# Issuing the second prompt tile's load when the first has landed, in an 8-core decoder step

## The chip, the cores and the metric

The kernel runs on all 8 cores of one Trainium2 chip. Each core works on its own prompt sequence and its own 16 sample sequences; the cores exchange nothing. The metric is the device time in microseconds of the slowest core, as the median of several executions.

## What is computed

The reference is one inference step of a decoder with two trunk layers, run for a prompt group (8 sequences of 2048 positions) and a sample group (128 sequences of 8 new positions) with the same weights:

```
for l in range(DEPTH):                                   # DEPTH = 2, D_MODEL = 1024
    mod = silu(c) @ w_ada[l] + b_ada[l]                  # (B, 6 D): sh1, sc1, g1, sh2, sc2, g2
    h = rmsnorm(x, norm_mix[l]) * (1 + sc1) + sh1
    if l even: mix = concat(pool_mixer(h @ w_in0 ...), gated short conv) @ w_out0
    else:      mix = (u * spatial_gating(rmsnorm(v))) @ w_out1
    x = x + g1 * mix
    h = rmsnorm(x, norm_ffn[l]) * (1 + sc2) + sh2
    x = x + g2 * (gelu-gated, width-3 causal conv of h @ ffn_up[l]) @ ffn_down[l]
y = rmsnorm(x, norm_final)
```

The outputs are y of both groups and the carried states of the pooling, the convolutions and the gating. What matters for this change is the start: the first norm needs the sum of squares of every column of x, and the first modulated input h needs x, its root and the first 16 columns of mod.

## The kernel before

**Tiling.** A core's prompt x is kept feature-major as four tiles of 128 x 8 x 512 float32 (2 MB each): tiles 0 and 1 are stream A (`xa`, `xp_d[0]` and `xp_d[1]`), tiles 2 and 3 are stream B (`xb`). The 128 sample columns (16 sequences of 8) are `xs_t` (512 KB) and travel with stream A. The trunk is eight stages, m0A, m0B, f0A, f0B, m1A, m1B, f1A, f1B: mixer and feed-forward of each layer, for stream A and then for stream B. Each stage runs while norm and modulation of the next one are fed in between.

**Weights.** Weights stream in pieces of 512 KB (bfloat16 in SBUF; twice as much is read, as float32) through seven slots, `wsl`. GpSimd issues them on the software DMA queue, in the order that a planner (`Plan`) wrote out; `tick()` (L1866 is its `dma_start`) issues those whose slot has come free. The pieces of `w_ada` of layer 0 with number below 6 first wait for `x_in[0]`, the semaphore of tile 0, so no weight load is issued until tile 0 has landed. The first seven issues behind that wait are four pieces of `w_ada`, one of `w_in` and two more of `w_ada`; the pieces 6 and 7 of `w_ada` follow when slots 0 and 1 come free.

**The opening**, one function of that name for each engine:

- SyncE (L2212 on, all loads by the helper at L2187) issues the conditioning vectors `ct`, the parameters `par`, tile 0, tile 1 and the sample columns `xs` one behind the other. Then it waits for `mod_made` to be 4 (L2219), issues the pooling history `stp` (it lands in `R`) and the conv history, waits for `ha_made` and `hd_made`, and issues the two `xb` tiles. Its queue is the hardware DMA queue.
- ScalarE: silu of `ct`; wait for `x_in[0]`; eight squares of tile 0; wait for `xs_in`; squares of the samples; wait for `ob_full` and copy the root of tile 0 (`rstd`) out of PSUM; wait for `x_in[1]`; eight squares of tile 1; copy the roots of tile 1 and of the samples; then, for q of 0 to 3, half of the modulated rows `ha`.
- TensorE: `ada(0, 0)`, the sums over tile 0, `ada(0, 1)`, the spread of the roots of tile 0, sums of the samples and of tile 1, `ada(0, 2)`, the second spread, `ada(0, 3)`, then `ada(0, 4)` to `ada(0, 7)` with the first products of `w_in` (`open_k`) in between. Each `ada` waits for its piece of `w_ada`.
- VectorE: for each `ada` the addition of the bias into `mod` (and, for pieces 4 to 7, the norm's scale, which raises `mod_made`); `xb <- xa * rstd` for 16 rows; the other half of `ha`; then the samples' modulation. After that come the pooling differences of m0A, which need `stp`.
- GpSimd: constants, the weight issues, the power of -1/2 for the roots (L1874), and from m0A on copies such as the pooling history into `R` (L1870).

All matmuls stand at one line (L671, inside `gemm`), all activations at L1062, the two VectorE helpers at L1389 and L1392.

Of the kernel before, what the change touches and what calls it, by code (L numbers as in the profile page):

```python
# [351 lines left out]
def build_program():  # L352
# [75 lines left out]
    def sem(name):  # L428
        return es.enter_context(nc.semaphore(name))
# [10 lines left out]
    x_in = [sem(f"x_in{i}") for i in range(4)]  # L440
# [1742 lines left out]
    def sp_program(e):  # L2183
        fins = [0]

        def load(out, in_, done):
            e.dma_start(out=out, in_=in_).then_inc(done, 16)  # L2187
# [25 lines left out]
        def opening():  # L2213
            load(ct_ap, ct_d[:, :, :], ct_in)
            load(par_t[:, :], par_d[:, :], par_in)
            load(xa_t[:, 0, :, :], xp_d[0], x_in[0])
            load(xa_t[:, 1, :, :], xp_d[1], x_in[1])
            load(xs_t[:, :, :], xs_d[:, :, :], xs_in)
            e.wait_ge(mod_made, 4)  # L2219
            load(stp_ap, stp_d[:, :], stp_in)  # L2220
            load(hist_t[:, :, :, :], sts_d[:, :, :].rearrange("p (r c) w -> p r c w", c=2), sts_in)
            e.wait_ge(ha_made, 8)
            e.wait_ge(hd_made, 8)
            for ti in range(2):
                load(xb_t[:, ti, :, :], xp_d[2 + ti], x_in[2 + ti])
# [57 lines left out]
        def ending():  # L2283
# [5 lines left out]
            for hh in range(2):  # L2289
                e.wait_ge(xend_made, hh + 1)  # L2290
                store(yp_d[:, hh * 4:hh * 4 + 4, 1920:2048], o3[:, hh * 4:hh * 4 + 4, :], ysl_out)

        opening()
        mixer0("m0A", 0)
        hist_load(0, 0)
# [127 lines left out]
```

## Time and profile before

| what | us |
|---|---|
| median of the runs shown | 1528.03 (1527.17 to 1633.7) |
| the profiled execution, its own time | 1526.68 |
| its span, first to last instruction of the slowest core (core 1) | 1525.1 |
| spans of the eight cores | 1515.7 to 1525.1 |
| TensorE busy, core 1 | 1428.4 (94%) |
| VectorE busy, core 1 | 1037.2 (68%) |

The profile is of core 1. Times are counted from the start of its span; 1.6 us of the execution's own time lie outside the span. "To landing" is the time from the issue of a DMA to the last of its semaphore's increments. In the tables of stretches, the DMA share is the mean busy share of the core's 16 DMA engines, and the rate counts the bytes written into SBUF.

### The profile page before, as it was taken

Reading aid. Unit: us, or ns where it says so; the run is one execution under the profiler, and the core shown is the slowest. Engines: PE = TensorE matmul, PEld = TensorE weight load, DVE = VectorE, ACT = ScalarE, POOL = GpSimd, SP = SyncE. Lnnn points to the kernel's source line nnn. Section 1 sums busy time; section 2 is a strip of 40 time slices with the busy share of each in tenths; the row PEclk is TensorE's granted clock in tenths of the full one; section 3 lists DMA queues with packets and bytes.
Section 4 is the critical chain, followed back from the end, with each engine's and each line's share of the span. In section 5 each row is a group of like instructions: output and inputs, shape, how many; then the busy total and the mean of one; then the engine's idle time right before and its main releaser. Section 6 shows DMA issues by size and latency. Waiting matters only on the chain.

```text
span 1525.1 us, 27114 instructions; the slowest of 8 cores (1515.7 to 1525.1 us)
## 1 busy us (share of the span) xinstructions
PE 1428.4 (94%) x9294; PEld 749.6 (49%) x9294; DVE 1037.2 (68%) x1061; ACT 799.7 (52%) x978; POOL 339.4 (22%) x773
## 2 busy tenths in 40 slices
PE   1777997999999999999998999999999999999996
PEld 1444553455555544454456666545555544444444
DVE  1665566667679777758855533666858977867886
ACT  3354155557466546645545515546737764655453
POOL 2211121223233212222213002112223131212120
PEclk9998999999999999999999999999999999999998
DMA  9939638555559545546634733445444444445523
GB/s 213 214 92 165 102 65 139 102 101 105 91 90 164 102 68 97 86 81 106 105 70 70 140 53 61 74 83 95 81 81 80 86 77 73 79 70 126 137 44 111
DMA packets 62251, 151.71 MB, mean 99 GB/s; under 512 B 12962, under 2 KB 27938, under 8 KB 61604
## 3 DMA queue, kind: packets, MB, share of 16 engines
q0 software_dynamic: 33984, 120.34, 47.7%
q1 hardware_dynamic: 28132, 29.64, 6.3%
q8 instruction: 76, 1.25, 0.3%
q14 instruction: 59, 0.48, 0.1%
HBM read 252.42 MB, written 17.85 MB: 177 GB/s over the span
## 4 chain that ended last, share of the span: by engine, by line
PE 78%; DVE 7%; DMA 6%; ACT 4%; issue 4%; POOL 0%; DVEq 0%; ACTq 0%; SPq 0%; POOLq 0%
PE pp L671 72%; PE ps L671 6%; DMA wsl<-w_ada 4%; DVE Y L1389 3%; ACT Y L1062 2%; DVE R L1392 1%; ACT E L1062 1%; DVE Y L1392 1%; DMA xa<-xp 1%; ACT hb L1062 1%; DMA R<-stp 1%; ACT ha L1062 1%; DVE ha L1389 1%; DVE xb L1389 0%; DMA yp<-ha 0%
## 5 line engine op out<-in xcount | busy, mean ns | idle before, releaser
L1389 DVE SCALAR_TENSOR_TENSOR Y<-E,par_t,Y 128x1184 f32<-128x1184 f32 (+1 forms) x368 | 502.0, 1366 | 232.7 <-ACT Y L1062 177.4
L671 PE MATMUL pp<-ha,wsl 128*128 128x512 bf16 (+1 forms) x1840 | 427.5, 383 | 1.8 <-DVE xa L1389 1.0
L671 PE MATMUL pp<-R,wsl 128*128 128x512 bf16 (+2 forms) x1928 | 421.6, 375 | 0.6 <-DVE xb L1389 0.6
L671 PE MATMUL pp<-hb,wsl 128*128 128x512 bf16 x1792 | 405.1, 385 | 12.5 <-DVE xb L1389 8.0
L1062 ACT ACTIVATE E<-pp 128x1024 f32<-128x1024 f32 x192 | 196.4, 1023 | 304.7 <-PE pp L671 298.5
L671 PEld LDWEIGHTS pp<-R,wsl 128*128 128x128 bf16 x1928 | 185.2, 98 | 211.4 <-issue 1.1
L671 PEld LDWEIGHTS pp<-hb,wsl 128*128 128x128 bf16 x1792 | 175.9, 99 | 226.6 <-issue 27.2
L1062 ACT ACTIVATE Y<-E,par_t 128x1184 f32<-128x1184 f32 (+1 forms) x184 | 240.6, 1308 | 87.1 <-DVE E L1392 29.7
L671 PEld LDWEIGHTS pp<-ha,wsl 128*128 128x128 bf16 x1840 | 176.4, 99 | 193.7 <-issue 14.0
L1870 POOL COPY cffn<-E 128x2 f32<-128x2 f32 x176 | 92.5, 526 | 435.7 <-ACT E L1062 435.7
L1392 DVE TENSOR_TENSOR R<-Y 128x1184 bf16<-128x1184 f32 (+1 forms) x86 | 112.2, 1304 | 6.2 <-ACT Y L1062 5.3
L1062 ACT ACTIVATE Y<-Y 128x1184 f32<-128x1184 f32 (+1 forms) x88 | 97.9, 1112 | 17.3 <-DVE Y L1389 17.2
L1389 DVE SCALAR_TENSOR_TENSOR xa<-pp,mod,xa 128x1024 f32<-128x1024 f32 x64 | 79.8, 1278 | 31.7 <-PE pp L671 31.7
L1389 DVE SCALAR_TENSOR_TENSOR xb<-pp,mod,xb 128x1024 f32<-128x1024 f32 (+3 forms) x80 | 83.3, 1065 | 23.9 <-PE pp L671 23.9
L1062 ACT ACTIVATE Y<-pp 128x1024 f32<-128x1024 f32 x33 | 33.5, 1015 | 100.1 <-PE pp L671 70.3
L1866 POOL DMA_DIRECT2D wsl<-ffn_up x88 | 46.9, 533 | 173.7 <-PE pp L671 82.1
L671 PE MATMUL ps<-ha,wsl 128*128 128x128 bf16 x896 | 69.8, 223 | 2.6 <-DVE ha L1392 2.0
L671 PEld LDWEIGHTS ps<-ha,wsl 128*128 128x128 bf16 x896 | 59.5, 99 | 24.3 <-issue 3.6
L671 PE MATMUL ps<-sc_t,wsl 128*128 128x17 bf16 x768 | 26.9, 172 | 43.8 <-DMA wsl<-w_ada 43.5
L1062 ACT ACTIVATE E<-ps 128x128 f32<-128x128 f32 x92 | 24.4, 265 | 78.9 <-PE ps L671 73.0
L1062 ACT ACTIVATE hb<-xb 128x512 bf16<-128x512 f32 (+2 forms) x88 | 46.6, 581 | 25.5 <-DVE xb L1389 25.5
L671 PEld LDWEIGHTS ps<-sc_t,wsl 128*128 128x128 bf16 x768 | 26.0, 98 | 56.0 <-issue 49.4
(112 smaller groups left out, 998.1 us busy)
## 6 DMA issues: line engine op xcount, KB each, us to landing
wsl<-ffn_up POOLq DMA_DIRECT2D x88, 512.0 KB, 5.8
wsl<-w_ada POOLq DMA_DIRECT2D x48, 512.0 KB, 8.5
wsl<-ffn_down POOLq DMA_DIRECT2D x32, 448.0 KB, 5.1
wsl<-w_in POOLq DMA_DIRECT2D x16, 512.0 KB, 12.0
wsl<-w_out POOLq DMA_DIRECT2D x16, 512.0 KB, 6.8
wsl<-ffn_down POOLq DMA_DIRECT2D x16, 512.0 KB, 5.4
wsl<-w_uv POOLq DMA_DIRECT2D x16, 512.0 KB, 6.2
o_ffn_s<-E SPq DMA_DIRECT2D x88, 80.0 KB, 4.6
```

Source lines behind the costliest of these rows:

```text
L671: last = e.matmul(out, lhsT=l, rhs=r, start=start and i == 0, stop=stop and i == len(terms) - 1)
L1062: return e.activation(out=out, in_=in_, func=func, **kw)
L1389: return e.scalar_tensor_tensor(out=out, in0=in0, scalar=scalar, in1=in1, op0=op0, op1=op1)
L1392: return e.tensor_tensor(out=out, in0=in0, in1=in1, op=op)
L1866: e.dma_start(out=wsl[slot][:, 0:n], in_=src).then_inc(w_full[slot], 16)
L1870: return e.tensor_copy(out=out, in_=in_)
```

## The change

SyncE waits for the first tile's semaphore between the issue of the first tile and that of the second. Nothing else differs.

```
         def opening():
             load(ct_ap, ct_d[:, :, :], ct_in)
             load(par_t[:, :], par_d[:, :], par_in)
             load(xa_t[:, 0, :, :], xp_d[0], x_in[0])
+            e.wait_ge(x_in[0], 16)
             load(xa_t[:, 1, :, :], xp_d[1], x_in[1])
             load(xs_t[:, :, :], xs_d[:, :, :], xs_in)
             e.wait_ge(mod_made, 4)
```

## Rows read from the trace of the kernel before

**Rows 1.** The page: its first line, and the chain's shares of the span by line
```profile
span 1525.1 us, 27114 instructions; the slowest of 8 cores (1515.7 to 1525.1 us)
...
PE pp L671 72%; PE ps L671 6%; DMA wsl<-w_ada 4%; DVE Y L1389 3%; ACT Y L1062 2%; DVE R L1392 1%; ACT E L1062 1%; DVE Y L1392 1%; DMA xa<-xp 1%; ACT hb L1062 1%; DMA R<-stp 1%; ACT ha L1062 1%; DVE ha L1389 1%; DVE xb L1389 0%; DMA yp<-ha 0%
```

**Rows 2.** The chain in order of time, 0 to 110 us: start, length
```profile
1.98 11.90 DMA xa<-xp
...
14.50 0.50 POOL wsl L1866
...
15.21 12.90 DMA wsl<-w_ada
...
31.43 4.27 ACT ha L1062 x8
...
52.21 10.78 DMA R<-stp
```

**Rows 3.** Timeline of SyncE's queue, 0 to 110 us: start, length of all
```profile
1.98 0.89 SPq L2187 DMA_DIRECT2D xa<-xp  x2
2.91 0.43 SPq L2187 DMA_DIRECT2D xs_t<-xs  x1
...
52.21 0.33 SPq L2187 DMA_DIRECT2D R<-stp  x1
```

**Rows 4.** To landing: tile xa on core 1; issues to 130 us; tile xa, core 4
```profile
DMA to landing us min/median/max: 11.9/15.1/18.3
...
xs_t<-xs SPq DMA_DIRECT2D x1, 512.0 KB, 22.8
...
par_t<-par SPq DMA_DIRECT2D x1, 254.0 KB, 4.4
Y<-ct SPq DMA_DIRECT2D x1, 68.0 KB, 2.1
...
DMA to landing us min/median/max: 10.6/14.1/17.6
```

**Rows 5.** DMA from 0 to 14 us, and stretches: engines' busy, PEclk, DMA share, GB/s
```profile
DMA packets 469, 3.03 MB, mean 217 GB/s; under 512 B 48, under 2 KB 304, under 8 KB 304
...
0.00:2.00 2.00, 0.00 (x0) 0.00 (x0) 0.00 (x0) 0.00 (x0) 0.97 (x10) 1.00 0.00 0
...
12.00:14.00 2.00, 0.00 (x0) 0.00 (x0) 0.00 (x0) 0.04 (x1) 0.00 (x0) 1.00 0.95 279
...
16.00:18.00 2.00, 0.00 (x0) 0.00 (x0) 0.00 (x0) 2.00 (x5) 2.00 (x5) 1.00 0.99 344
...
34.00:36.00 2.00, 0.17 (x7) 0.20 (x8) 2.00 (x5) 1.68 (x4) 0.00 (x0) 1.00 1.03 170
```

**Rows 6.** DMA queues from 18 to 20 and from 56 to 58: packets, MB, share
```profile
q1 hardware_dynamic: 82, 0.36, 53.2%
q0 software_dynamic: 25, 0.10, 33.5%
...
q0 software_dynamic: 60, 0.24, 63.1%
q1 hardware_dynamic: 47, 0.18, 35.8%
```

**Rows 7.** To landing of the w_ada pieces issued at 14.5 and at 29.5
```profile
wsl<-w_ada POOLq DMA_DIRECT2D x1, 512.0 KB, 10.4
...
wsl<-w_ada POOLq DMA_DIRECT2D x1, 512.0 KB, 20.1
```

**Rows 8.** Timelines of POOL, ACT, PE and DVE, 0 to 110: start, busy, [idle before <-releaser]
```profile
14.49 2.31 POOL L1866 DMA_DIRECT2D wsl<-w_ada  x4 [11.59 <-DMA xa<-xp]
...
25.78 1.06 ACT L1062 ACTIVATE ha<-xs_t 128x1024 bf16<-128x1024 f32 x1 [7.55 <-DMA xs_t<-xs]
30.93 0.60 ACT L1062 ACTIVATE rstd<-pp 128x512 f32<-128x512 f32 x1 [4.10 <-PE pp L671]
...
43.99 0.58 PE L671 MATMUL ps<-sc_t,wsl 128*128 128x17 bf16 x16 [1.77 <-DMA wsl<-w_ada]
...
49.95 0.55 PE L671 MATMUL ps<-sc_t,wsl 128*128 128x17 bf16 x16
...
51.64 0.18 DVE L1392 TENSOR_TENSOR mod<-ps,par_t 128x34 f32<-128x34 f32 x1
```

**Rows 9.** A stretch of low TensorE clock (columns as in rows 5)
```profile
59.00:61.00 2.00, 2.00 (x9) 0.90 (x7) 0.00 (x0) 0.35 (x2) 0.00 (x0) 0.50 1.10 211
```

More of the change, by code:

```diff
@@ L2216, in opening @@
             load(xa_t[:, 0, :, :], xp_d[0], x_in[0])
+            e.wait_ge(x_in[0], 16)
             load(xa_t[:, 1, :, :], xp_d[1], x_in[1])
```

## The prediction

> **What bounds the kernel now.** I read the page first. Nearly the whole chain that ended last is TensorE work, and the loads stand in it with a few per cent: 4% for w_ada, 1% for xa, 1% for stp [rows 1]. That is the opening, and the change touches nothing else, so the second view is the chain in order of time. It begins with the load of tile 0 (1.98 to 13.9), goes on to the first weight issue at 14.5, to a piece of w_ada, to the squares of tile 1 at 31.4, and later to the load of stp at 52.2, which takes 10.8 us [rows 2]. All of that is on the path that sets the end: there is no absolute time in this kernel that could swallow a shift of it.
>
> Third, the landings. SyncE issues tile 0 at 1.98, tile 1 at about 2.4 and xs at 2.91 [rows 3]. They land 11.9, 18.3 and 22.8 us after their issues, so at 13.9, 20.7 and 25.7 [rows 4]. Fourth, the DMA engines. They move 279 GB/s at a share of 0.95 just before tile 0 lands and 344 GB/s at 0.99 in 16 to 18 [rows 5], though the weights are issued from 14.5 [rows 8]: the software queue has only 0.10 MB in 18 to 20, beside 0.36 MB of the hardware queue [rows 6]. So tile 1 fills the time before the first weight bytes arrive. Then weights come back to back: the first w_ada piece lands at 14.5 + 10.4 = 24.9, the eighth at 29.5 + 20.1 = 49.6 [rows 7]. Eight pieces after the first (one is w_in) take 24.7 us, 3.1 us each, at a DMA share of 1.03 [rows 5]. The DMA engines are the resource of the first 50 us; TensorE still waits 1.8 us for a piece at 44.0 [rows 8].
>
> **The change, part by part.** It adds one wait to SyncE's queue. Behind it stand tile 1, xs, and then the wait for mod_made before stp at 52.2 [rows 3]. Neither that wait nor the xb loads behind it feel a SyncE that is held until 14: only tile 1 and xs move. No DMA is added or removed. What changes is when DMA engines have work.
>
> *Lost work before tile 0 lands.* By 14.0 us 3.03 MB have been moved [rows 5]. The loads ct, par and tile 0 are 68 + 254 + 2048 KB, [rows 4] for the first two and a tile's 4096 x 128 float32, 2.43 MB in all. The other 0.60 MB is tile 1: engines that had finished their share of tile 0 went on with it while the slowest was still at tile 0. With the wait, they sit idle. At 344 GB/s that is 1.7 us of DMA work.
>
> *Lost work at the restart.* SyncE sees the semaphore, issues, and the first bytes of tile 1 arrive later. The first issue of all (ct, 1.1 us) had moved nothing by 2.0 us [rows 5], and 68 KB had landed 2.1 us after issue [rows 4], so the gap lies between 0.9 and 2.1 us. I take 1.5, the middle of the two. In the kernel before, the engines work through it.
>
> *What comes back.* Tile 0 has the engines to itself and may land sooner. If it lands as now, the gain g is 0. If tile 1's bytes were in its way in full, tile 0 lands when 2.43 MB are through. The last 0.60 MB of the 3.03 took 2.1 us at 279 GB/s, so the upper bound of g is about 1.9 us (landing at 12.0). Core 4 has tile 0 landed 10.6 us after issue with tile 1 behind it just the same [rows 4], so the slow engine of core 1 is partly its own affair. I take g = 0.8.
>
> *Sum.* All DMA work behind tile 0 ends later by 1.7 + 1.5 - g = 2.4 us. The ends are 1.7 + 0.9 - 1.9 = 0.7 and 1.7 + 2.1 = 3.8.
>
> *Who pays it.* By the time of the second w_ada piece, tile 1 and xs are through in both kernels (both queues are served in turn, below), and from there the pieces follow at their 3.1 us. So the second to the eighth piece land 2.4 us later each. TensorE's waits for them and the power and spread of the roots move with them: the copy of rstd from 30.9 to 33.3, the squares of tile 1 from 31.4 to 33.8, the eighth piece from 49.6 to 52.0, and the issue of stp from 52.2 to 54.6. The DMA backlog that stp meets is the same, 2.4 us later, so it lands 2.4 us later too. One cover exists: TensorE takes the eighth piece at 49.95 for 0.55 us, and VectorE adds its bias only at 51.64 [rows 8], 1.1 us later. If rstd were not delayed, 1.1 of the 2.4 us would be hidden; but rstd hangs on the second piece, so I count no cover, and 1.1 goes into the lower end: 0.7 - 1.1 = -0.4.
>
> *What stays hidden.* Tile 1 is late by more than the shift, because it now shares with weights. If it moves at 344 GB/s from 1.5 us after tile 0 has landed, and the weights' bytes begin 4.5 us after it, as now, it has 3 us alone; 1.0 of its 2.1 MB is left then, 64 of its 128 rows of 16 KB (8 x 512 float32), four for each engine. One weight packet between any two costs 4 x 0.43 = 1.7 us more: 25 weight packets took 33.5% of 16 engines over 2 us, 0.43 us each [rows 6]. Tile 1 lands at 20.7 + 2.4 + 1.7 = 24.8 and is needed at 33.8: nothing. The xs load lands at 25.7 + 2.4 + 1.7 = 29.8; its squares take 1.06 us [rows 8] and end at 30.9, and ScalarE is next wanted at 33.3. In the kernel before, that slack is 30.93 - 26.84 = 4.1 us; 2.4 are left.
>
> A rule of the Trainium skill speaks against the change: the page DMA: Bandwidth & Descriptors, section Rules for kernel authors, says to issue a DMA early and wait late, since the fixed cost of setup and completion then overlaps. The same page puts that fixed cost at about 2.0 us for the software path; an estimate by it would be 2.0 us for the restart in place of my 1.5, and 2.9 in all. The trace agrees in kind: 68 KB took 2.1 us [rows 4].
>
> The profiled execution took 1526.68 us: 1525.1 of span [rows 1] and 1.6 around it. With 2.4 it becomes 1529.1. It stands 1.35 under the median of the runs shown, so against the median 1528.03 I say 1530.4.
>
> **The rivals.** *The samples' load becomes the wait (slower).* The place is ScalarE's wait for xs ahead of rstd, at 25.8 now. For it speaks that tile 1, xs and seven weight pieces now start together, and nothing in this trace shows 16 KB packets against weights for long. If an engine takes four weight packets for each of tile 1 (equal bytes), xs lands 4 x 3 x 0.43 = 5.2 us later still, at 35.0, and its squares end 2.8 us after rstd is wanted. If the weights went wholly first, what is left of tile 1 (1.0 MB) and xs (0.5 MB) would come after the seventh piece, which is due at 24.9 + 6 x 3.1 + 2.4 = 45.9; at 344 GB/s they end at 50.3 and the squares of xs at 51.4, 18.1 us past 33.3. It decides from 2.4 us of further delay on. Against it: in 56 to 58 the queues had 60 and 47 packets of like size [rows 6], even turns. Time: 1533.2 for equal bytes, 1548.5 at the extreme.
>
> The skill's page DMA: Bandwidth & Descriptors, section Queues, rings and completion order, has each engine go round the queues with work one packet at a time; by that rule this rival stays out, and the rows at 56 agree.
>
> *Tile 0 gains what the others lose.* g reaches 1.9, the restart gap is 0.9, and VectorE's 1.1 us hides some or all of it: from -0.4 to 0.7, so 1527.6 to 1528.7. For it: the rate rises from 279 to 344 GB/s once the start is over [rows 5]. Against: the rate was the engines' with a share of 0.95, so they were busy, and a slow engine doesn't speed up by its neighbours' idling.
>
> *The clock decides, not the shift (either sign, faster here).* Stretches at a granted clock of 0.50 (1.2 GHz) exist, as at 59 to 61 [rows 9], after the engine had waited in the opening's gaps. Their length changes with how the gaps fall, and cores of one execution differ by 9.4 us [rows 1] on the same program. If core 1's gaps come to lie as those of the fastest, the time is 1530.4 - 9.4 = 1521.0. For it: all gaps to 110 us are moved. Against: a uniform shift keeps the gaps' lengths.
>
> *The wait does nothing.* It would have to be met already when SyncE comes to it at 2.4; tile 0 lands at 13.9. Excluded.
>
> **How the numbers follow.** Forecast, 1530.4, 0.62, its own range 1527 to 1533. Samples' load, 1533.2 to 1548.5, 0.10. Gains and losses even, about 1528, 0.14. Clock, 1521.0, 0.12, and 0.02 for what I don't see. The range holds the forecast, the even case, the equal-bytes end of the samples' case and half of the clock's: 1524 to 1537. A bound of 2% (30.6 us, about what a measurement of this kernel can tell from no change) is beyond every case, the extreme of 18.1 us more included. So within 2%: 0.97; slower 0.02; faster 0.01.
>
> **What would show it.** Tile 0 lands between 12.0 and 13.9, and tile 1 is issued 0.1 us later. In the stretch of some 1.5 us behind it the DMA share falls to nearly nothing. Tile 1 lands near 25 and xs near 30; the copy of rstd starts near 33, stp is issued near 54.6 and lands 10.8 us later. Wrong would be: xs landing beyond 32 with ScalarE waiting for it and not for TensorE; the eighth piece of w_ada landing at 49.6 or before; or stp issued at 52 or before.

## The result and the profile after

| | before | changed |
|---|---|---|
| median, 9 executions each | 1528.43 | 1533.56 |
| ratio, 95% interval | | 1.0030 (1.0018 to 1.0041) |
| the profiled execution's own time | 1526.68 | 1532.67 |
| span of its slowest core | 1525.1 (core 1) | 1531.0 (core 5) |

Three of the nine changed executions and one of the nine before ran in a slower state of the chip and lift the medians; without them the medians are 1532.58 and 1528.27, 4.3 us apart. By the interval the change costs 2.8 to 6.3 us. It is slower, by some 0.3%, inside the stated range of 1524 to 1537 and far inside 2%. The forecast was 2.4 us, below that interval, and its own range ended at 1533. The two profiles have different slowest cores, so rows of after are set beside core 5 of before where that matters.

The chain in order of time, changed kernel, core 5 (start, length):

```profile
1.98 11.43 DMA xa<-xp
...
14.03 0.50 POOL wsl L1866
...
17.34 31.06 DMA wsl<-w_ada
...
56.92 10.05 DMA R<-stp
```

Beside [rows 2] there is one difference. One w_ada piece, issued at 17.3 and landing at 48.4, is now the path for 31 us, and no squares stand in it. In the kernel before, the chains of five of the eight cores (0, 2, 4, 6 and 7) already went this way, and those of cores 1, 3 and 5 went over the squares of tile 1; in the changed kernel all eight go by that one piece. So the weight stream now sets the pace everywhere. The load of stp starts 4.7 us later than in [rows 2], 4.5 later than on core 5 of before, and takes 10.05 us in place of 10.78.

SyncE's queue, and the landings of tile xa, changed kernel, core 5:

```profile
1.98 11.83 SPq L2187 DMA_DIRECT2D xa<-xp  x2
13.85 0.43 SPq L2187 DMA_DIRECT2D xs_t<-xs  x1
56.92 0.33 SPq L2187 DMA_DIRECT2D R<-stp  x1
```

```profile
DMA to landing us min/median/max: 11.4/11.5/11.6
```

The first row now spans 11.8 us, since the second issue of xa waits. Tile 0 lands 11.4 us after its issue, at 13.4, and tile 1 11.6 us after 13.5, at 25. Before it was 11.9 and 18.3 on core 1 [rows 4]. Now one-microsecond stretches around the restart; the last two columns are the DMA share and GB/s. First the changed kernel, core 5:

```profile
12.00:13.00 1.00, 0.00 (x0) 0.00 (x0) 0.00 (x0) 0.00 (x0) 0.00 (x0) 1.00 0.20 82
13.00:14.00 1.00, 0.00 (x0) 0.00 (x0) 0.00 (x0) 0.51 (x1) 0.00 (x0) 1.00 0.00 0
14.00:15.00 1.00, 0.00 (x0) 0.00 (x0) 0.00 (x0) 1.00 (x3) 0.97 (x2) 1.00 0.00 0
15.00:16.00 1.00, 0.00 (x0) 0.00 (x0) 0.00 (x0) 1.00 (x3) 1.00 (x3) 1.00 0.67 197
16.00:17.00 1.00, 0.00 (x0) 0.00 (x0) 0.00 (x0) 1.00 (x3) 1.00 (x3) 1.00 0.78 262
```

Then the kernel before, the same core:

```profile
12.00:13.00 1.00, 0.00 (x0) 0.00 (x0) 0.00 (x0) 0.00 (x0) 0.00 (x0) 1.00 1.12 311
13.00:14.00 1.00, 0.00 (x0) 0.00 (x0) 0.00 (x0) 0.61 (x2) 0.09 (x1) 1.00 0.78 262
14.00:15.00 1.00, 0.00 (x0) 0.00 (x0) 0.00 (x0) 1.00 (x4) 1.00 (x2) 1.00 0.92 328
15.00:16.00 1.00, 0.00 (x0) 0.00 (x0) 0.00 (x0) 1.00 (x3) 1.00 (x3) 1.00 1.20 344
16.00:17.00 1.00, 0.00 (x0) 0.00 (x0) 0.00 (x0) 1.00 (x3) 1.00 (x3) 1.00 0.95 311
```

Read the last column downward. The 5 us moved 1.56 MB before and 0.54 MB after. The missing 1.02 MB are 3.0 us at 344 GB/s. Two whole microseconds, 13 to 15, have no byte in them. ScalarE, changed kernel, core 5 (start, busy, idle before and its releaser):

```profile
30.48 1.06 ACT L1062 ACTIVATE ha<-xs_t 128x1024 bf16<-128x1024 f32 x1 [12.73 <-DMA xs_t<-xs]
35.09 0.60 ACT L1062 ACTIVATE rstd<-pp 128x512 f32<-128x512 f32 x1 [3.55 <-PE pp L671]
```

The samples land at 30.4, and their squares start 4.7 us later than in [rows 8]. It costs nothing: they are done at 31.5, and rstd is still released by TensorE, 3.55 us later.

TensorE at the eighth w_ada piece, core 5, in the kernel before and in the changed one. That piece landed at 49.1 before and lands at 55.0 now:

```profile
50.91 0.55 PE L671 MATMUL ps<-sc_t,wsl 128*128 128x17 bf16 x16
```

```profile
55.35 0.55 PE L671 MATMUL ps<-sc_t,wsl 128*128 128x17 bf16 x16 [0.56 <-DMA wsl<-w_ada]
```

The piece is 5.9 us later and its use 4.4: before, TensorE was still busy when it landed and took it 1.8 us later; now TensorE waits for it.

### The profile page after: what moved, and what is told of

Its sections match the earlier page's. It is cut to its first block, busy times and chain, and to the rows that moved or that the text cites. A ratio compares the mean times of both kernels' runs of the same rounds, so it can differ in the third digit from the quotient of the medians.

```text
span 1531.0 us, 27115 instructions; the slowest of 8 cores (1516.3 to 1531.0 us)
## 1 busy us (share of the span) xinstructions
PE 1428.5 (93%) x9294; PEld 748.8 (49%) x9294; DVE 1036.7 (68%) x1061; ACT 799.7 (52%) x978; POOL 340.9 (22%) x773
## 4 chain that ended last, share of the span: by engine, by line
PE 78%; DVE 7%; DMA 7%; issue 4%; ACT 4%; POOL 0%; DVEq 0%; ACTq 0%; SPq 0%; POOLq 0%
PE pp L671 71%; PE ps L671 6%; DMA wsl<-w_ada 5%; DVE Y L1389 3%; ACT Y L1062 2%; DVE R L1392 1%; ACT E L1062 1%; DVE Y L1392 1%; DMA xa<-xp 1%; ACT hb L1062 1%; DMA R<-stp 1%; DVE ha L1389 0%; DVE xb L1389 0%; ACT ha L1062 0%; DVE xa L1389 0%
## 5 line engine op out<-in xcount | busy, mean ns | idle before, releaser
L1062 ACT ACTIVATE Y<-Y 128x1184 f32<-128x1184 f32 (+1 forms) x88 | 97.9, 1112 | 17.4 <-DVE Y L1389 17.3
L671 PEld LDWEIGHTS ps<-sc_t,wsl 128*128 128x128 bf16 x768 | 25.9, 98 | 63.8 <-issue 57.3
## 6 DMA issues: line engine op xcount, KB each, us to landing
wsl<-w_in POOLq DMA_DIRECT2D x16, 512.0 KB, 12.6
```

Source lines behind the costliest of these rows:

```text
L671: last = e.matmul(out, lhsT=l, rhs=r, start=start and i == 0, stop=stop and i == len(terms) - 1)
L1062: return e.activation(out=out, in_=in_, func=func, **kw)
```

## The experiments

The kernel's time is set by its slowest core, so the table gives two views of each profile: the eighth w_ada piece's landing (issue plus time to landing, mean of the eight cores), and the issue of stp, which is the end of the opening on SyncE (mean and latest core). The medians are against the kernel before on the same chip. The first two rows are the profiles of the result. Of the twelve experiments the first four ran on one chip, the next four on a second, the last four on a third; the first two of these chips have no profile of the kernel before, so landings there are best compared with the other kernels of their chip.

| run | tile 0 lands | 8th piece lands | stp issued, mean / latest | median, before's | ratio (95%) |
|---|---|---|---|---|---|
| before, first profile | 13.5 | 49.4 | 52.0 / 52.4 | | |
| changed, first profile | 13.0 | 54.0 | 56.2 / 57.3 | 1533.56, 1528.43 | 1.0030 (1.0018 to 1.0041) |
| change again | 12.6 | 52.9 | 55.1 / 57.1 | 1530.30, 1526.09 | 1.0031 (1.0020 to 1.0042) |
| samples ahead of the wait | 13.0 | 51.5 | 54.2 / 55.7 | 1528.84, 1526.09 | 1.0012 (0.9987 to 1.0037) |
| only the samples wait | 13.1 | 49.4 | 51.9 / 52.6 | 1525.78, 1526.09 | 0.9998 (0.9989 to 1.0008) |
| wait for par | 13.6 | 49.6 | 52.3 / 52.9 | 1526.20, 1526.09 | 0.9998 (0.9989 to 1.0007) |
| change, weights early | 14.2 | 50.4 | 56.8 / 57.5 | 1532.36, 1528.54 | 1.0023 (1.0012 to 1.0033) |
| weights early alone | 14.4 | 51.0 | 53.1 / 53.7 | 1528.56, 1528.54 | 0.9992 (0.9970 to 1.0013) |
| two waits | 13.0 | 54.0 | 59.3 / 60.2 | 1535.81, 1528.54 | 1.0046 (1.0033 to 1.0059) |
| stp early (mod_made 2) | 13.9 | 51.0 | 46.5 / 47.5 | 1524.10, 1528.54 | 0.9969 (0.9957 to 0.9980) |
| before again, one execution | 13.5 | 49.6 | 51.9 / 52.3 | 1525.48, 1526.17 | |
| weights early again, one execution | 13.8 | 49.1 | 51.5 / 52.1 | 1524.73, 1526.17 | |
| change, stp early | 12.9 | 52.7 | 48.7 / 50.4 | 1525.90, 1526.17 | 1.0000 (0.9991 to 1.0008) |
| stp earlier (mod_made 1) | 13.3 | 50.3 | 42.6 / 43.0 | 1522.65, 1526.17 | 0.9977 (0.9967 to 0.9987) |

**The change once more**, with no further edit.

> The changed kernel once more, beside the others on one chip, as the yardstick. Idle theory (the DMA engines have nothing queued from the end of tile 0 to the first bytes of tile 1, and the weight stream that gates the opening ends later by that time) and mixing theory (beside that, tile 1's 16 KB rows and the weight rows now share the engines for longer and each takes longer): both expect 4 to 6 us over the kernel before, stp issued some 4 us later, mean of the cores. Clock theory (the shift is small and the cores' clock stretches fall worse by chance): the difference changes from chip to chip and may vanish here.

It repeats: 4.2 us by the medians. On the mean core the eighth piece lands 3.6 us later, and stp is issued 3.2 us later, than in the kernel of this chip in which only the samples wait (below), which takes the time of before; on the latest core stp is 4.4 us later. The clock theory fell: the repeat gives nearly the same loss, and the opening's own events carry it.

**The samples ahead of the wait.**

```
             load(xa_t[:, 0, :, :], xp_d[0], x_in[0])
+            load(xs_t[:, :, :], xs_d[:, :, :], xs_in)
             e.wait_ge(x_in[0], 16)
             load(xa_t[:, 1, :, :], xp_d[1], x_in[1])
-            load(xs_t[:, :, :], xs_d[:, :, :], xs_in)
```

> The wait stays, but the 0.5 MB of xs are issued ahead of it, behind tile 0. Idle theory: xs fills 1.5 us of the gap (0.5 MB at 344 GB/s), so the last w_ada piece of the opening and stp come 1.5 us sooner than in the changed kernel, and the time is 2.5 to 4 us over before. Mixing theory: tile 1 mixes with the weights as much as in the changed kernel, so at most those 1.5 us are won. A theory in which xs behind tile 1 is what ScalarE waits for: the whole loss goes, time as before.

The eighth piece lands 1.5 us earlier than in the changed kernel, which is the bytes of xs at 344 GB/s, and the medians say 2.8 us over before. On the mean core 1.7 us of DMA work are missing from 10 to 18 us beside the next kernel, in place of 2.8. Core 1 of this run:

```profile
12.00:13.00 1.00, 0.00 (x0) 0.00 (x0) 0.00 (x0) 0.00 (x0) 0.00 (x0) 1.00 0.89 360
13.00:14.00 1.00, 0.00 (x0) 0.00 (x0) 0.00 (x0) 0.49 (x1) 0.00 (x0) 1.00 0.32 127
14.00:15.00 1.00, 0.00 (x0) 0.00 (x0) 0.00 (x0) 1.00 (x3) 0.96 (x2) 1.00 0.02 8
```

The idle theory's number was met. The samples' wait is not the cost, since most of the loss stays when xs is there at 14. The time's own interval reaches below 1, so the size rests on the landings.

**Only the samples wait, and a wait for par.** Two kernels in which SyncE waits as well, but the engines have something queued meanwhile.

```
             load(xa_t[:, 0, :, :], xp_d[0], x_in[0])
             load(xa_t[:, 1, :, :], xp_d[1], x_in[1])
+            e.wait_ge(x_in[0], 16)
             load(xs_t[:, :, :], xs_d[:, :, :], xs_in)
```

> The wait stands behind tile 1, so it holds back xs alone. The engines have tile 1 queued while SyncE waits. Idle theory and mixing theory: no gap, nothing new mixed: within 1 us of the kernel before, stp issued within 0.5 us of before. If the wait itself on SyncE, or xs being late, were what costs: 4 to 5 us over before, as in the changed kernel.

```
             load(xa_t[:, 0, :, :], xp_d[0], x_in[0])
+            e.wait_ge(par_in, 16)
             load(xa_t[:, 1, :, :], xp_d[1], x_in[1])
```

> The wait ahead of tile 1 is for the parameters (landed by 4 to 6 us) in place of tile 0. Tile 1 is issued some 3 us later than before but while tile 0 is still in flight. Idle theory: the engines never run dry, so within 1 us of before. A theory in which any spacing of the two tiles costs (or helps tile 0 to land earlier): tile 0 lands up to 0.5 us earlier as in the changed kernel and the time moves by as much.

SyncE's queue in the first (core 5) and in the second (core 4):

```profile
13.49 0.33 SPq L2187 DMA_DIRECT2D xs_t<-xs  x1
52.16 0.33 SPq L2187 DMA_DIRECT2D R<-stp  x1
```

```profile
1.98 3.91 SPq L2187 DMA_DIRECT2D xa<-xp  x2
5.93 0.54 SPq L2187 DMA_DIRECT2D xs_t<-xs  x1
52.79 0.33 SPq L2187 DMA_DIRECT2D R<-stp  x1
```

Both kernels equal the one before within 0.1%. A wait of 11 us on SyncE costs nothing if tile 1 is behind tile 0 in the queue; issuing tile 1 3 us later costs nothing while tile 0 is in flight. What costs is the time in which the engines have nothing queued, the dry time.

**Weights early, with and without the change.** GpSimd's first weight loads wait for the parameters in place of tile 0.

```
                 if spec[0] == "ada" and spec[1] == 0 and spec[2] < 6:
-                    e.wait_ge(x_in[0], 16)
+                    e.wait_ge(par_in, 16)
```

> The changed kernel, with the weight pieces waiting for the parameters (landed at 4 to 6 us) in place of tile 0, so weight rows can fill the gap behind tile 0. Idle theory: no engine is without work, the last w_ada piece of the opening lands at its time of before (49.4, mean of the cores) or sooner. Mixing theory: weights now share the engines with tile 0 and with tile 1, so it lands 1 to 3 us later than 49.4 though nothing was idle. The total time may be longer for another reason, since tile 0, tile 1 and xs now land later and the squares wait for them; the piece's landing is what tells.

> The kernel before, with the same early weights and no added wait. Idle theory: there was no gap to fill, so the last w_ada piece lands at 49.4 as before. Mixing theory: 1 to 3 us later, with the weight packets' mean time up from 395 ns to 410 ns or more. Against the run with the wait and early weights: idle theory, no difference in that landing; if the wait costs by something else, 2 us or more between the two.

With the change and weights to fill the gap, the eighth piece lands at 50.4, in place of 54.0 in the changed kernel's first profile, and no later than the 51.0 of the kernel of the same chip that has early weights and no wait: the weights' loss is gone. The loss in time is not, because another wait has taken its place. That filling the gap gives the time back is therefore shown for the weights alone. ScalarE, core 3 of this run:

```profile
35.07 1.06 ACT L1062 ACTIVATE ha<-xs_t 128x1024 bf16<-128x1024 f32 x1 [16.34 <-DMA xs_t<-xs]
36.04 0.58 ACT L1062 ACTIVATE rstd<-pp 128x512 f32<-128x512 f32 x1
```

The whole idle time is now ahead of the samples' squares, and none is left ahead of rstd. It follows the squares of xs at once, 36.0 against 30.9 in [rows 8], and that is the samples' rival of the prediction, brought about by an edit.

Weights early alone leaves the time as it was, and here the eighth piece lands at 51.0, 1.6 us late with no gap. That looked like the mixing theory, until it was compared on one chip.

**The kernel before, and early weights again**, no further edit, side by side.

> The kernel before, for a profile on the same chip as the next three. Every theory: the last w_ada piece of the opening lands at 49.4 (mean of the cores, within 0.5), with the engines' busy time up to there at 47.5 us and weight packets of 395 ns.

> Weights waiting for the parameters, no added wait, once more for its profile, beside the kernel before on the same chip. Mixing theory: the engines' busy time up to the last w_ada piece is again 1 to 2 us longer than in the kernel before, and that piece lands as much later. Chip-to-chip theory (the 1.6 us seen before came from comparing two chips): under 0.5 us between the two.

On this chip the piece lands at 49.1 with early weights and at 49.6 in the kernel before. The mixing theory fell in the form stated, that the piece lands 1 to 2 us later for sharing. The 1.6 us of the second chip came from a comparison with a profile from another chip; what the kernel before does on that chip was not profiled. A smaller effect of mixing remains, and the section on the prediction comes back to it.

**Two waits.** Tile 1 in halves, the second half behind the first one's landing.

```
             e.wait_ge(x_in[0], 16)
-            load(xa_t[:, 1, :, :], xp_d[1], x_in[1])
+            load(xa_t[:, 1, 0:4, :], xp_d[1][:, 0:4, :], x_in[1])
+            e.wait_ge(x_in[1], 16)
+            load(xa_t[:, 1, 4:8, :], xp_d[1][:, 4:8, :], x_in[1])
...
             # ScalarE
-            e.wait_ge(x_in[1], 16)
+            e.wait_ge(x_in[1], 32)
             squares(0, 1, range(8))
```

> The changed kernel with tile 1 cut in two halves of 1 MB, the second issued only when the first has landed (ScalarE waits for both). The second restart of some 1.8 us falls where weights are queued. Idle theory: the engines work through it, so the opening's last w_ada piece and the time are within 0.5 us of the changed kernel. A theory in which each issue-to-first-byte gap of tile 1 is itself on the path: 1.8 us more than the changed kernel. Mixing theory alone: no clear difference, since the bytes that share with weights are nearly the same.

The weight stream behaves as the idle theory says: the eighth piece lands at 54.0, as in the changed kernel's first profile, and 3.0 us after the 51.0 of early weights alone on this chip, which is about what one dry gap costs. So the second restart, beside queued weights, adds nothing that can be seen there. The time, though, is 7.3 us over before, some 3 more than the change. ScalarE of core 1:

```profile
37.51 1.06 ACT L1062 ACTIVATE ha<-xs_t 128x1024 bf16<-128x1024 f32 x1 [20.16 <-DMA xs_t<-xs]
38.47 0.58 ACT L1062 ACTIVATE rstd<-pp 128x512 f32<-128x512 f32 x1
```

The samples now land 7 us later than in the changed kernel, and rstd 3.4 us. The difference is the slack that they had there: the same rival has decided again. My expectation had not looked at xs behind the second half.

**stp earlier.**

```
-            e.wait_ge(mod_made, 4)
+            e.wait_ge(mod_made, 2)
             load(stp_ap, stp_d[:, :], stp_in)
```

> The kernel before, with stp issued when mod_made is 2 in place of 4, some 6 us sooner. It asks whether the path really goes through the landing of stp, by which a shift of the opening reaches the end. If it does: VectorE's idle time of 5.4 us ahead of m0A's first pooling difference shrinks, the last two w_ada pieces come up to 1.5 us later, and the time is 2 to 5 us under before. If a shift of the opening is carried by something else: no change or a loss of the 1.5 us.

> The kernel before, with stp issued when mod_made is 1, some 3 us sooner still than at 2. At 2, stp landed at 55.9, and VectorE is ready for it at about 58 to 59; so nothing is left to win: within 1 us of the kernel with stp at 2, 3 to 5 us under before.

The second of them has 1 in place of 2. VectorE at the first pooling difference that needs stp, in the kernel before (core 7, third chip):

```profile
62.87 0.60 DVE L1392 TENSOR_TENSOR R<-R 128x352 f32<-128x352 f32 x1 [4.72 <-POOL R L1870]
```

and with mod_made 1 (core 5, same chip):

```profile
59.55 0.53 DVE L1392 TENSOR_TENSOR R<-R 128x352 f32<-128x352 f32 x1 [0.60 <-ACT R L1062]
```

VectorE had waited 4.7 us for the copy behind stp; now it comes 3.3 us earlier and waits 0.6 us, for ScalarE and no longer for that copy. The time falls by 4.4 us at 2 and by 3.5 us at 1; their intervals overlap. Both are faster than the kernel before and the changed one, and they show that the path goes through the landing of stp.

**The change and stp early together**, the two edits in one kernel.

> The changed kernel with stp issued when mod_made is 2. If the shift of the opening reaches the end by way of the samples' and weights' landings whatever stp does: the loss of the change adds to the gain, 4 us over the early-stp kernel, about the kernel before. If stp's wait was what carried the shift: the time of the early-stp kernel, 4 us under before. Its opening also repeats the changed kernel's gap and mixing on this chip: the last w_ada piece 3 to 5 us after that of the kernel before, 1.4 of it by stp's own bytes.

The loss and the gain cancel: 1525.9, the time of before, and 3.3 us over the kernel with mod_made 1 on this chip. VectorE at its first pooling difference, core 4:

```profile
63.12 0.53 DVE L1392 TENSOR_TENSOR R<-R 128x352 f32<-128x352 f32 x1 [0.41 <-ACT R L1062]
```

It comes there as late as the kernel before, and without a wait for stp. So the shift reaches the end by the weights and the norm, whether stp is waited for behind them or not. This run also shows the gap best, because its cores differ so clearly. The stretches 13 to 15 on core 4 and on core 5, its neighbour in number:

```profile
core 4: us, PE busy (x) PEld busy (x) DVE busy (x) ACT busy (x) POOL busy (x), PEclk, DMA share, GB/s
...
13.00:14.00 1.00, 0.00 (x0) 0.00 (x0) 0.00 (x0) 0.99 (x2) 0.46 (x1) 1.00 0.00 0
14.00:15.00 1.00, 0.00 (x0) 0.00 (x0) 0.00 (x0) 1.00 (x3) 1.00 (x3) 1.00 0.00 0
...
core 5: us, PE busy (x) PEld busy (x) DVE busy (x) ACT busy (x) POOL busy (x), PEclk, DMA share, GB/s
...
13.00:14.00 1.00, 0.00 (x0) 0.00 (x0) 0.00 (x0) 1.00 (x3) 1.00 (x2) 1.00 1.13 229
14.00:15.00 1.00, 0.00 (x0) 0.00 (x0) 0.00 (x0) 1.00 (x4) 1.00 (x3) 1.00 0.70 229
```

Core 5 has the squares of tile 0 started at 12.35 and bytes again in 13 to 14. Core 4 starts them at 13.01, 0.7 us later, and has none before 15. Cores 0, 2, 5 and 6 are of the first kind and issue stp at 46.95 to 47.92; cores 1, 3, 4 and 7 are of the second and issue it at 49.76 to 50.44. There is one of each kind in every pair 0/1, 2/3, 4/5, 6/7.

## Why the prediction came out as it did

The direction and the mechanism came out, and the time lies in the stated range. The size, 2.4 us, was little more than half of the measured 4.3, and above the sum's own bound of 3.8. The term of the sum that was mis-sized most is the restart, as it is on the late cores.

*Lost work before tile 0 lands.* Core 5 of after moved 82 GB/s in 12 to 13, where it had moved 311; the tail went dry as described.

*The restart.* I took 1.5 us, between 0.9 and 2.1, for every core. Over the three profiles with the change's gap (the two of the changed kernel and that with stp early), the time from the landing of tile 0 to tile 1's first DMA packet is 1.0 to 1.15 us on 14 of 24 cores, 2.0 to 2.6 us on nine, and 1.35 us on one. On core 5 of after it is 2.3 (13.4 to 15.7). Most of the second kind is outside my bounds, whose upper end was a load issued when nothing else ran. In each pair 0/1, 2/3, 4/5 and 6/7 of these profiles one core issues stp 0.4 to 3.0 us later than the other, and that core has the longer span in all twelve pairs. Nine of the twelve late cores have the long restart; three do not, among them core 7 of after, which issues stp last of all (57.3) with a restart of 1.35. So the restart is a part of what makes a core late, and not all of it.

*Mean and latest core.* The metric is the slowest core, and my sum was for a typical one. In the repeat, the DMA engines did 5.1 us of work in 10 to 18 on the mean core, where the kernel in which only the samples wait did 7.9: 2.8 us are missing, near my 2.4 and inside 0.7 to 3.8, and stp is 3.2 us late. The latest core's 4.4 are outside. The mean core of the first profile is outside as well: its stp moved from 52.0 to 56.2, by 4.1 us, with 2.7 us of DMA work missing. So the slowest core explains a part of the miss only.

*What comes back.* I took g = 0.8. The mean core of the first profile gained 0.4 (13.5 to 13.0), core 5 nothing (13.3 on core 5 of before, 13.4 after). With core 5's own 2.3 and 0 in place of 1.5 and 0.8 my sum reads 1.7 + 2.3 = 4.0 us, beside 4.2 and 4.3 by the medians. These two values were chosen after the fact, so the agreement is no test of the sum.

*Who pays it.* The chain carried it in the places worked out: on core 5 rstd at 35.1 against 30.9, stp issued at 56.9 against 52.4, and landed 10.05 us after that. I had one shift for all of them. Measured, the eighth piece moved by 5.9, rstd by 4.2 and stp by 4.5: TensorE had slack of 1.8 us at that piece, and it hid what the piece lost beyond the norm. That nothing later takes the shift up was right in kind; the kernel with both edits shows it.

*What stays hidden.* xs at 30.4 for a forecast of 29.8 and a limit near 32: right. Its rival did not decide here, but it did in two experiments, where xs landed at 35 and 37.5. So the decision point was real, and in the change 3.5 us of slack were left, more than the 2.4 worked out, since rstd moved by 4.2.

*The rule.* The Trainium skill's page DMA: Bandwidth & Descriptors, in its Rules for kernel authors, asks for an early issue and a late wait. The prediction's estimate by that page's fixed cost was 2.9 us in all, nearer than mine and still short of the 4.2 and 4.3 measured; the restart itself came out on both sides of the 2.0 us, at 1.0 to 1.15 on one kind of core and 2.0 to 2.6 on the other. The two controls narrow the rule for this kernel: a late issue costs only when the engines run out of queued work before its first bytes.

*Beyond the dry time.* In the repeat the eighth piece lands 3.6 us late on the mean core, and 2.8 us of DMA work are missing from 10 to 18. The loss builds up early: the first w_ada piece lands 2.5 us late, the second 3.0. Part of what is beyond the missing work is in the packets. The software queue from 20 to 30 us (packets, MB, share of 16 engines), core 4 of the repeat, then core 4 of the kernel in which only the samples wait:

```profile
q0 software_dynamic: 234, 0.89, 59.0%
```

```profile
q0 software_dynamic: 433, 1.58, 94.0%
```

The share times 160 us, over the packets, is 403 ns for one weight packet against 347. On the mean core it is 394 against 350, and over some 287 packets on 16 engines that is 0.8 us. From 32 to 46, with tile 1 and xs landed, the two kernels have 360 and 356 ns. So the mixing theory had a true part: in the stretch where tile 1 and xs still share the engines, a weight packet takes longer, and this comes on top of the dry time.

*What stays open.* In the first profile 2.7 us of DMA work are missing on the mean core and the eighth piece is 4.6 us late; longer weight packets, 408 ns against 353 from 20 to 30, make 0.9 of the rest. On core 5 the piece is 5.9 us late with 3.6 us missing, and a weight packet takes 381 ns against 362 there; some 2 us of that are not accounted for. Why one core of each pair restarts late isn't shown either; that the pair's other core has just begun its own tile 1 fits the rows, but no kernel held one core back to test it.

## What to carry to other kernels

Where a DMA stream gates a stage, count its empty microseconds, not the spacing of its issues. In this kernel a wait ahead of a load was free as long as the load was issued well before the transfer in flight had ended, or another one was queued behind it; it cost tail plus restart when nothing was queued, and some more for the packets that then shared the engines. With several cores and the slowest as the metric, bound such a gap by the worst core, not by a typical one. And before a shift is called hidden or carried, find the next load that would be waited for (xs here) and how far it is from deciding.

## What the runs showed of the hardware

The restart from a landed load to the next one's first bytes took 1.0 to 1.15 us on 14 of 24 cores and 2.0 to 2.6 on nine, and in the kernel with both edits each pair of neighbouring cores had one of each. A weight packet took 394 ns beside tile 1's rows and 360 after them, in the repeat on the mean core. The cores of the kernel before issue stp within 1.05 us of each other; with the wait they spread over 2.2 us in the first profile and 3.9 in the repeat.
